# Sharing the normalisation of attention weights between VectorE and GpSimd in a fused two-block kernel

## The diff under test

In every unit GpSimd multiplies the weights of heads 2 and 3, and VectorE those of heads 0 and 1; the reciprocal stays on VectorE. TensorE's `turn2` waits for both. GpSimd's part counts on a semaphore of its own, `pnb_done`, which reuses `pooled_done` of the first block. GpSimd's order is written anew: the four `behind_gate` of z 4 to z 7 stand before all 16 `normed`, and those of z 0, 1 and 2 stand after `normed(4)`, `normed(8)` and `normed(12)`.

```diff
+        pnb_done, PNB_0 = pooled_done, 4 + NB
...
             def turn2(n):
-                pe.wait_ge(pn_done, PN_0 + 4 * n + 4)
+                pe.wait_ge(pn_done, PN_0 + 2 * n + 2)
+                pe.wait_ge(pnb_done, PNB_0 + 2 * n + 2)
...
-                for h in range(4):
+                for h in range(2):
                     dve.tensor_scalar(p_s[:, s_, h, k0:2 * P], p_s[:, s_, h, k0:2 * P], rs2[:, s_, h:h + 1], None, ALU.mult).then_inc(pn_done, 1)
...
-            for m in (4, 5, 6, 7, 0, 1, 2):
+            def normed(n):
+
+                blk, kind = UNITS2[n]
+                k0 = P if n == 0 else 0
+                pool.wait_ge(pn_step, 3 * blk + 2 + kind)
+                for h in range(2, 4):
+                    pool.tensor_scalar(p_s[:, n % 2, h, k0:2 * P], p_s[:, n % 2, h, k0:2 * P], rs2[:, n % 2, h:h + 1], None, ALU.mult).then_inc(pnb_done, 1)
+
+            for m in range(4, 8):
                 behind_gate(m)
+            for n in range(len(UNITS2)):
+                normed(n)
+                if n % 4 == 0 and n:
+                    behind_gate(n // 4 - 1)
```

## The computation

```python
# sliding window, per block of 128 queries: keys of the block and of the one before
logits = jnp.einsum('bnqhgd,bnjhd->bnhgqj', qb, kb).astype(jnp.float32) * (dh ** -0.5)
...
m = jnp.maximum(jnp.max(logits, axis=-1, keepdims=True), sink)
p = jnp.exp(logits - m)
probs = p / (jnp.sum(p, axis=-1, keepdims=True) + jnp.exp(sink - m))
out = jnp.einsum('bnhgqj,bnjhd->bnqhgd', probs.astype(v.dtype), vb)
...
# memory attention: 256 keys for every query
logits = jnp.einsum('bshd,bmhd->bhsm', q, mem_k).astype(jnp.float32) * (dh ** -0.5)
probs = jax.nn.softmax(logits, axis=-1)
out = jnp.einsum('bhsm,bmhd->bshd', probs.astype(mem_v.dtype), mem_v)
...
y = jnp.concatenate([y_a, y_b, y_c], axis=-1) * jax.nn.silu(z)
x = x + rms_norm_2(y @ w_out[layer], post_norm_g[layer])
```

## Where the time went without the edit

| | before |
|---|---|
| median of 3 runs | 2182.08 us (2181.91 to 2182.37) |
| profiled execution, its own time | 2180.35 us |
| span of the profiled execution | 2178.5 us |
| TensorE matmul busy | 2141.2 us, 98% of the span |
| VectorE busy | 1405.1 us, 64% |
| ScalarE busy | 908.9 us, 42% |
| GpSimd busy | 1093.3 us, 50% |

### One profiled run, no edit

The page is one execution under the profiler, slowest core; times in us unless marked ns, Lnnn a source line. Parts: engine busy times, 40 slices in busy tenths (PEclk is TensorE's granted clock), DMA queues, the critical chain, the costliest instruction groups (busy, mean ns, idle before and its releaser), DMA issues.

```text
span 2178.5 us, 29832 instructions
## 1 busy us (share of the span) xinstructions
PE 2141.2 (98%) x10520; PEld 1786.9 (82%) x10520; DVE 1405.1 (64%) x2810; ACT 908.9 (42%) x1610; POOL 1093.3 (50%) x859
## 2 busy tenths in 40 slices
PE   7999999999999999999999999999999999999998
PEld 7988788998888778887887878788888888888976
DVE  5256899999943577743677775766467746206934
ACT  5245522233225675433442232233456454227832
POOL 1488434465554354257555655656498623131173
PEclk9999999999999999999999999999999999999999
DMA  4631111111234222145525444444966331111121
GB/s 143 190 103 64 63 51 52 48 49 34 73 107 129 67 65 93 36 158 166 179 97 184 150 145 169 142 162 166 348 219 198 107 116 59 40 48 40 59 107 78
DMA packets 255127, 245.29 MB, mean 113 GB/s; under 512 B 11905, under 2 KB 196894, under 8 KB 254990
## 3 DMA queue, kind: packets, MB, share of 16 engines
q1 hardware_dynamic: 250832, 230.31, 32.7%
q10 hardware_dynamic: 4158, 13.16, 1.5%
HBM read 178.73 MB, written 63.25 MB: 111 GB/s over the span
## 4 chain that ended last, share of the span: by engine, by line
PE 89%; DVE 5%; POOL 2%; issue 2%; ACT 2%; DMA 0%; SPq 0%; DVEq 0%; ACTq 0%; POOLq 0%
PE ps L1054 31%; PE ps L1402 17%; PE ps L1426 9%; PE ps L1472 9%; PE ps L1254 6%; PE ps L1702 3%; PE ps L1369 2%; PE ps L1227 2%; PE ps L1293 1%; PE ps L1276 1%; PE ps L1680 1%; PE ps L1123 1%; PE ps L1160 1%; POOL w_lo L3309 1%; POOL wo_lo L3641 1%
## 5 line engine op out<-in xcount | busy, mean ns | idle before, releaser
L3309 POOL TENSOR_TENSOR w_lo<-w_raw,w_hi 128x256 fp32r<-128x256 f32 (+2 forms) x271 | 310.0, 1167 | 523.9 <-ACT w_hi L1731 523.7
L1054 PE MATMUL ps<-x_hi,w_hi 128*128 128x512 f32 (+2 forms) x960 | 358.0, 373 | 1.0 <-POOL w_lo L3309 1.0
L1054 PE MATMUL ps<-x_lo,w_hi 128*128 128x512 f32 (+2 forms) x960 | 358.5, 373 | 0.0
L1054 PE MATMUL ps<-x_hi,w_lo 128*128 128x512 f32 (+2 forms) x960 | 356.7, 372 | 0.0
L1054 PEld LDWEIGHTS ps<-x_hi,w_hi 128*128 128x128 f32 x960 | 180.4, 188 | 31.8 <-POOL w_lo L3309 2.1
L1054 PEld LDWEIGHTS ps<-x_hi,w_lo 128*128 128x128 f32 x960 | 180.6, 188 | 28.8
L1054 PEld LDWEIGHTS ps<-x_lo,w_hi 128*128 128x128 f32 x960 | 180.1, 188 | 28.6 <-issue 0.2
L2620 DVE MATCH_REPLACE8 score<-best,score 128x400 f32<-128x400 f32 (+3 forms) x224 | 184.2, 822 | 0.0
L2616 DVE MAX8 best<-score 128x8 f32<-128x400 f32 (+3 forms) x224 | 180.5, 836 | 1.3
L1731 ACT CAST w_hi<-w_raw 128x1024 fp32r<-128x1024 f32 (+1 forms) x129 | 127.8, 991 | 103.7 <-PE ps L1054 68.5
L1426 PE MATMUL ps<-x_hi,wr_hi 128*128 128x512 f32 x380 | 138.3, 395 | 0.0
(11 more groups left out here) (482 smaller groups left out, 5457.0 us busy)
## 6 DMA issues: line engine op xcount, KB each, us to landing
w_raw<-in_w_in SPq DMA_DIRECT2D x74, 512.0 KB, 3.7
wdr<-as_scratch SPq DMA_DIRECT2D x77, 256.0 KB, 3.8
rawg<-in_w_gate_up SPq DMA_DIRECT2D x22, 512.0 KB, 3.9
rawu<-in_w_gate_up SPq DMA_DIRECT2D x22, 512.0 KB, 5.2
wdr<-in_w_down SPq DMA_DIRECT2D x22, 512.0 KB, 3.7
as_scratch<-ac SPq DMA_DIRECT2D x44, 256.0 KB, 2.7
wt_scratch<-wdr SPq DMA_DIRECT2D x33, 256.0 KB, 4.8
as_scratch<-a SPq DMA_DIRECT2D x33, 256.0 KB, 2.7
```

The costliest lines, as they stand in the source:

```text
L1054: mm = pe.matmul(ps[:, b, 0:n], w[:, s, P * k:P * k + P], r[:, k, t0:t0 + n], start=k == 0 and i == 0, stop=k == kd - 1 and i == 2 and ext ...
L3309: low = pool.tensor_tensor(w_lo[:, p % 2, a:a + step], w_raw[:, p % 2, a:a + step], w_hi[:, p % 2, a:a + step], ALU.subtract)
```

## A guess before measuring

The kernel was taken to be bound by TensorE's work plus its waits, with VectorE's latency, not load, on the path. Head 4.35, middle 3.7 and tail 0.92 sum to 8.97 us on 2182.08: 2191.0, range 2187.0 to 2196.6.

## On the chip

About level: a run takes 0.48% more time than it did.

| | before | after |
|---|---|---|
| median of 5 runs | 2182.08 us (2180.21 to 2183.07) | 2192.74 us (2191.26 to 2193.59) |
| profiled execution, its own time | 2180.35 us | 2193.35 us |
| its span | 2178.5 us | 2191.6 us |

The changed kernel is slower: the ratio is 1.0048, with a 95% interval of 1.0037 to 1.0058, or 8.1 to 12.7 us. The forecast was 2191.0 with a range of 2187.0 to 2196.6. Two of the twelve runs of e5_wide, of 3534.64 and 4285.85 us, are not in its ratio, and what made them so long no run shows.

A forecast was written before the change was run, and what follows sets the result against it.

The forecast's parts named there:

- head: Unit 0's GpSimd multiplies queue behind a panel piece; TensorE idles 4.9 us before turn 0, net cost 4.35 us.
- rival 2: TensorE's idle time in the head drops its clock to 1.2 GHz, losing some 1.8 us: 2192.8, chance 0.2.
- middle: Turns 3 to 13: longer latency to the last multiply costs 1.24 us a cycle, 3.7 us for three.
- tail: Turn 15, already waiting, gets the whole added latency of 0.92 us (0.64 to 1.16), lost to the end.
- A clock of 0.5 after 1985: Sign in the changed profile that the forecast is wrong and rival 2 holds.
- lower bound of a cycle: Cost of one middle cycle with GpSimd's multiplies at 0.85 each and no wait at turn 7: 0.55 us.
- VectorE's relief: Two multiplies fewer per unit on VectorE free 0.57 us; only 0.1 us helps a turn, the rest becomes idle.
- Rival 1: VectorE's second multiply waits for GpSimd's: two take 1.54 us, latency 2.53, time 2196.4; chance 0.2.
- Rival 3: VectorE's freed 0.57 us counts in full in each of 15 units, 8.6 us: faster, 2177.8; chance 0.03.
- Rival 4: GpSimd's multiplies hardly exceed VectorE's four, so latency is hidden and only the head remains: 2186.4; chance 0.1.

The follow-up runs named there:

- e5_wide: As e1_order, but GpSimd's two multiplies by a pointer become one tensor_tensor of 128x512 with broadcast reciprocals: 2182.50 us, ratio 1.0004 to the kernel before.
- e4_warm: Changed kernel plus 30 unused matmuls on TensorE in front of turn 0, filling its idle time: 2191.68 us, ratio 1.0044 to the kernel before.
- e1_order: Changed kernel with unit 0's two GpSimd multiplies moved ahead of the last panel group (z 7): 2188.19 us, ratio 1.0030 to the kernel before.
- e2_unit0: Changed kernel's GpSimd order, but GpSimd multiplies only in unit 0, VectorE all heads elsewhere: 2188.49 us, ratio 1.0031 to the kernel before.
- e3_even: As e1_order, but GpSimd multiplies two heads only in even units, VectorE all four in odd ones: 2182.46 us, ratio 1.0004 to the kernel before.
- e6_three: As e1_order, but GpSimd multiplies three heads of every unit and VectorE one: 2200.44 us, ratio 1.0082 to the kernel before.
- e7_one: As e1_order, but GpSimd multiplies one head of every unit and VectorE three: 2181.54 us, ratio 1.0004 to the kernel before.
- e8_zlate: Kernel before, with VectorE's product with the silu of z moved behind the next unit's normalisation: 2180.73 us, ratio 0.9996 to the kernel before.
- e9_both: Edits of e1_order and e8_zlate together on the changed kernel: 2185.52 us, ratio 1.0016 to the kernel before.

## Looking back

### Why the prediction was right, point by point

| term, us | forecast | changed kernel, stretch | what shows it |
|---|---|---|---|
| head, without the clock | 4.35 | 4.43 | turn 1 in e4_warm, 9.90 against 5.47 |
| clock in the head | 0 (rival 2: 1.8) | 2.06 | turn 1, 11.96 against 9.90 |
| middle, turns 2 to 13 | 3.7 | 3.59 | 91.41 - 81.33, less the 6.49 at turn 1 |
| tail, turns 14 and 15 | 0.92 | 1.41 | 103.70 - 92.21, less the 10.08 at turn 13 |
| sum | 8.97 | 11.49 | |

The right column is one profiled execution; the medians are 10.66 us apart.

**The head** was right in its mechanism and in size. The forecast had turn 0 late by 4.9 us, and it is late by 4.90. e1_order and e2_unit0 take it away and leave it alone, and neither agrees with the rival of either.

**The clock** was the term that I left out of the sum and gave a chance of 0.2 as rival 2. In the profiled execution it fell to 1.2 GHz in the window from 1986 to 1987, after some 2.8 us without a matmul, and came back at about 1993. A clock of 0.5 after 1985 was on my own list of signs that the forecast is wrong. So the step that failed is the sum's silent zero for the clock; rival 2 had the right mechanism, and its 1.8 us measured 2.1. Its time, 2192.8, is also nearer to the measured 2192.74 than the forecast's 2191.0; that it is so close is luck, since its sum is 10.7 where the stretch lost 11.5. In e2_unit0 the clock was low for a shorter part of the work and turn 1 lost 1.5 (11.36 against 9.90 in e4_warm), so the cost differs between executions of the same idle time. When the clock fell in each timed run is not shown, but its mean over the run is on record: 0.996 or 0.997 in all five of the changed kernel, and 0.997 to 0.999 in the 29 of the kernel before that stand beside e5_wide, whose times go from 2179.05 at 0.999 to 2184.75 at 0.997. Much of the spread between runs of one kernel thus goes with the clock. The Trainium skill, "TensorE: Matmul & The Clock Gate", section "HAM oscillation — how this bites in real kernels", warns of idle gaps in TensorE's work that throw it back to the lower clock; the rows above agree.

**The middle** came out at 3.59 for a forecast of 3.7. Turn 7 follows turn 5 after 12.76 us in place of 12.53, which is 0.23 more (forecast 0.33), and turn 9 follows turn 7 after 13.74 in place of 12.80, which is 0.94 more (forecast 0.91). GpSimd's two multiplies took 1.99 us, forecast 1.98, and from the reciprocal's end to a turn that waits there are 2.18 us, forecast 2.15. The 0.33 for turn 7 was a wait of 0.11 and a turn longer by 0.22, so it counts to the turn's end: turn 7 ends 12.75 after the end of turn 5 in place of 12.47, 0.28 more. The reciprocal of unit 7 ends 10.58 after the start of turn 5 in place of 10.75, where 0.1 was allowed for the relief. The prediction has turn 7 of the kernel before at 2025.36, out of the chain, in which a piece begins where the one before it ends. The timeline has its first transpose at 2025.20, while the last matmul of the values still runs; the 12.53 and 12.80 go by that:

```profile
2025.20 1.03 PE L1649 MATMUL ps<-ident,p_s 128*128 128x128 f32 x8
```

The lower bound of a cycle, 0.55, should have been 0.63 by the prediction's own terms (11.40 + 1.87 - 12.64), which moves the lower end of its sum from 6.7 to 6.9. e3_even and e6_three show that it is latency against slack: moved where there is slack it costs nothing, and half as much again costs 9.5 us more.

**VectorE's relief** I put at 0.57 us per unit, of which 0.1 would help. It is only 0.30: the two multiplies take 0.84 beside GpSimd, where four took 1.14. The size of that step was wrong; it did not matter, since VectorE then waits for logits anyway, as forecast (0.19 in front of L3187).

**Rival 1, the lock,** was given as 1.54 us for VectorE's two multiplies and a latency of 2.53. It did not hold in this form: 0.84, and 2.08 to the last multiply's end. Nor was there no interference: VectorE's second multiply lasted 0.57 in place of 0.35. In e5_wide, beside GpSimd's tensor_tensor, it did hold, with 1.40 for the two, and the third multiply of e7_one looks as if it was held as well. Why VectorE's second one gets in during GpSimd's multiply by a pointer, and not during its tensor_tensor, no run here settles. The Trainium skill, "SBUF — State Buffer", section "Who interferes with whom", has the one that comes second wait for the whole instruction of the other, if VectorE's is in a mode with two ports, and makes no difference between GpSimd's instructions. That agrees with e5_wide; for the multiply by a pointer the measured 0.57 decides otherwise.

**The tail** was too low by 0.5 us. The forecast gave turn 15 the longer latency and held that no multiply of an earlier unit stands in its chain. The latency is as forecast: 0.95 longer (2.18 against 1.23). But the chain does hold unit 14. Turn 14 has no logits in front of it, since there is no unit 16. In the kernel before it comes 5.18 us after turn 13, where turn 10 comes 6.29 after turn 9, and only 1.40 after its reciprocal's end, where other even turns have 2.5. So it had no slack for GpSimd's 2.18 and waits 0.64. With it the reciprocal of unit 15 ends 10.10 after turn 13 in place of 9.65, the other 0.45 us. e3_even shows this by itself: the wait at turn 14 is 0.62, that reciprocal ends 10.13 after turn 13, and the stretch is 0.6 longer.

**Rival 3,** that VectorE's relief counts, is refuted by e6_three. **Rival 4,** that only the head is left, by e1_order: 98.28 and not 92.2.

### What to carry to other kernels

When two engines look full, read which of load and latency the third one waits for: here VectorE was busy for 14.44 of 15 us and yet the waits for it were worth 1.3 us in all, while a slower engine in the last step of a chain cost its full extra time at each turn without slack. When work goes to another engine's queue, look first at what it stands behind there on the first pass: unit 0's two multiplies, 1.2 us behind the wrong item, made turn 1 6.5 us late, and to move them ahead gave 5.4 us back; the split in the other units cost the remaining 6.1. To shorten such a chain, move what is not needed for it behind it, as e8_zlate does, before moving the needed part to another engine. No split measured here is faster than the kernel before; with two heads in the even units, one head in all, or one wide instruction it is the same within the intervals.

### What the runs showed of the hardware

The clock fell in an idle time of 4.8 us, once 2.8 us after its start (changed kernel) and once 4.8 (e2_unit0), and work then ran at half clock for 4.7 and 3.3 us. Thirty matmuls of no use in that idle time kept the clock up, which brought turn 1 forward by 2.1 us.

Two multiplies of 128x256 by a pointer took GpSimd 1.99 us. One tensor_tensor over both, with the reciprocals broadcast, took 1.14, although it reads two inputs.

VectorE's multiplies beside GpSimd's: 0.84 for two and 1.29 for three by a pointer, 1.40 for two beside the tensor_tensor, against 1.14 for four alone. GpSimd's own first multiply took 1.08 and the second 0.92, and the second took 1.11 where VectorE's product with two inputs in SBUF ran beside it (e9_both).
